# Hybrid HGRN2 and pooling block on eight cores: the input projection's copies at another place of SP's queue, and the second gate computed in the first stage

### What is the reference?

```python
mod = silu(c) @ w_ada + b_ada                       # (B, 6D): sh_a, sc_a, gt_a, sh_m, sc_m, gt_m
u = rmsnorm(h, norm_mix_w) * (1 + sc_a) + sh_a
q, f_logit, v, g, p = split(u @ w_in)               # 4 x 512 and the pooling value, 512
mix = concat(hgrn2(q, f_logit, v, g), pool(p)) @ w_out
h = h + gt_a * mix
u = rmsnorm(h, norm_mlp_w) * (1 + sc_m) + sh_m
h = h + gt_m * (square(relu(u @ w_up)) @ w_down)
out = rmsnorm(h, norm_final_w)
```

### What was edited?

First, SP issues the ten copies of w_in as soon as `proj["f", 1, 1]` is signalled, the second forget product of tile 1. Then come gst0 and bg1, and `gate_keep1` follows at once.

Second, the four pieces of the second gate leave the ring. They become numbers 20 to 23 of the w_ada pieces in the first stage, and land in four places of hidT where the pieces 16 to 18 and a piece of w_out have been used up. POOL's queue issues them ahead of the first piece of w_up. `mod_gate1` now takes one piece at a time. Two stand behind the second p product of tile 1, two behind the fourth. They write the banks 6 and 7. `gate_add1` moves with them on DVE, round `decays(1, 1)`, and the products v 2 and v 3 of tile 1, which use these banks next, wait for it.

Third, the first `down_` of tile 0 takes its banks in order and no longer waits for the gate. Number and size of all matmuls, transfers and additions are the same.

```diff
-                pieces += U + [("gate", 0, i) for i in range(4)]
+                pieces += U
...
-            return i if i < 8 else (0, 1, 2, 8, 9, 10, 11, 12, 0, 1, 2, 12)[i - 8]
+            return i if i < 8 else (0, 1, 2, 8, 9, 10, 11, 12, 0, 1, 2, 12, 0, 1, 2, 3)[i - 8]
...
+            def mod_gate1(i):
+                r, half, off = ada_at(i), (i - 20) // 2, i % 2 * 256
+                w.wait_ge(ada_l[r], ada_l[r][i])
+                w.wait_ge(silu_a, silu_a["g", 1, 2 + half])
...
+                    if (t, which) == (1, "v"):
+                        w.wait_ge(gate_d, gate_d[1, j - 2])
...
-                        if t == 0 and j < 2:
-                            w.wait_ge(gate_d, gate_d[1, j])
...
-            for j in range(4):
-                tok_(1, "p", j)
+            tok_(1, "p", 0)
+            tok_(1, "p", 1)
+            mod_gate1(20)
+            mod_gate1(21)
+            tok_(1, "p", 2)
+            tok_(1, "p", 3)
+            mod_gate1(22)
+            mod_gate1(23)
...
+            gate_add1(0)
             decays(1, 1)
+            gate_add1(1)
...
-                    w.wait_ge(adap, adap[i - 8 if i < 19 else 15])
+                    w.wait_ge(adap, adap[15 if i == 19 else i - 8 if i < 20 else min(i - 4, 18)])
+                if i == 23:
+                    w.wait_ge(outp, outp[0, 3, 1])
...
-            for i in range(16, 20):
+            for i in range(16, 24):
                 ada_(i)
...
+            w.wait_ge(proj, proj["f", 1, 1])
+            for n in range(first):
+                if pieces[n][0] == "win":
+                    keep(n)
             w.wait_ge(gate_d, gate_d[0, 1])
...
-            for n in range(first):
-                if pieces[n][0] == "win":
-                    keep(n)
+            gate_keep1()
...
-                if t == 0:
-                    loads(at("wup", t, 8), at("wdn", t, 3))
-                    gate_keep1()
-                    loads(at("wdn", t, 3), at("wdn", t, 9))
-                else:
-                    loads(at("wup", t, 8), at("wdn", t, 9))
+                loads(at("wup", t, 8), at("wdn", t, 9))
```

More of the change, by code:

```diff
@@ L277, in store_tile @@
         def store_tile(kind, pc):
-            return {"win": 0, "wout": 1, "gate": 0}.get(kind, 1 + pc % 2)
+            return {"win": 0, "wout": 1}.get(kind, 1 + pc % 2)
         def casted(p):
@@ L283, in stored @@
         def stored(p):
-            return p[0] != "gate" and p[1] == store_tile(p[0], p[2])
+            return p[1] == store_tile(p[0], p[2])
         def w_view(n, off, dims):
@@ L352, in mod_gate0 @@
                 m.then_inc(adap.mark(i), 1)
[L354 to L362, removed]
+            def mod_gate1(i):
+                r, half, off = ada_at(i), (i - 20) // 2, i % 2 * 256
+                w.wait_ge(ada_l[r], ada_l[r][i])
+                w.wait_ge(silu_a, silu_a["g", 1, 2 + half])
+                for k in range(8):
+                    m = e.matmul(V(pb[6 + half], off, [[1, 256]], n=4), lhsT=V(cact, k * 4, [[1, 4]]),
+                                 rhs=ada_view(i, k * 256, [[1, 256]]), start=k == 0, stop=k == 7, skip_group_check=True)
+                m.then_inc(adap.mark(i), 1)
             def norm_tr(which, t, kps=range(4)):
@@ L636, in down_ @@
                     i = e.matmul(pb[j][:], lhsT=V(hidT, k * TT + j * 128, [[1, 128]]), rhs=W4(n, k % 4), start=k == 0, stop=k == 31)
-                last = 1 if (t, hf, kq) == (0, 0, 0) else 3
-                if j == last or kq == 7:
+                if j == 3 or kq == 7:
                     i.then_inc(downp.mark(t, hf, kq, j), 1)
-                if j == last:
+                if j == 3:
                     release[n] = (downp, (t, hf, kq, j))
             def down_all(t, hf, kq):
-                for j in (2, 3, 0, 1) if (t, hf, kq) == (0, 0, 0) else range(4):
+                for j in range(4):
                     down_(t, hf, kq, j)
@@ L818, in tensor_program @@
                         up_(t, m + 6)
-                if t == 0:
-                    mod_gate1(0)
-                    mod_gate1(1)
                 down_all(t, 0, 0)
@@ L1445, in gate_add1 @@
             def gate_add1(half):
-                w.wait_ge(adap, adap["g", half, 1])
+                w.wait_ge(adap, adap[21 + 2 * half])
                 w.wait_ge(small_l["bg1"], 16)
-                tt_(V(gbc[1], half * 512, [[1, 512]], n=4), V(pb[half], 0, [[1, 512]], n=4), V(gbc[1], half * 512, [[1, 512]], n=4),
+                tt_(V(gbc[1], half * 512, [[1, 512]], n=4), V(pb[6 + half], 0, [[1, 512]], n=4), V(gbc[1], half * 512, [[1, 512]], n=4),
                     ALU.add).then_inc(gate_d.mark(1, half), 1)
@@ L1593, in vector_program @@
                         relu_(t, m + 5, m + 6)
-                if t == 0:
-                    gate_add1(0)
-                    gate_add1(1)
                 for c in range(12, 16):
@@ L1737, in cast_ @@
                     w.wait_ge(adap, adap[place[n] - 2 if place[n] < 10 else place[n] - 8])
-                s_ = wada_d.ap()[20 + pc] if kind == "gate" else src[kind].ap()[pc]
+                s_ = src[kind].ap()[pc]
                 e.dma_start(out=w_all(n), in_=s_).then_inc(w_land(n).mark(n), 16)
```

### What does the profiler show before the change?

One profiled execution on the slowest core, in us unless ns is written; L12 is line 12 of the kernel. 1 busy time (PEld: TensorE's weight loads), 2 busy tenths in 40 slices (PEclk: granted clock), 3 DMA queues, 4 the chain that ended last, 5 costly groups with the idle time before them and its releaser, 6 DMA issues.

```text
span 2839.4 us, 46959 instructions; the slowest of 8 cores (2812.1 to 2839.4 us)
## 1 busy us (share of the span) xinstructions
PE 2728.9 (96%) x15632; PEld 1322.9 (47%) x15632; DVE 1569.2 (55%) x3090; ACT 1469.7 (52%) x2577; POOL 452.2 (16%) x564
## 2 busy tenths in 40 slices
PE   4699899999999999999999999999999999999998
PEld 2354354454544445454444545444454544445443
DVE  3646455465665646566564656556465655656522
ACT  4645265473654637465463746546374554627341
POOL 2201014021110303011030301203030120303000
PEclk9788999999999999999999999999999999999999
DMA  9868889988656667564766757476565657666553
GB/s 176 144 134 146 182 191 231 216 220 250 218 181 214 211 181 242 159 230 169 213 215 178 249 153 232 169 221 206 179 234 172 217 183 228 201 178 215 158 181 107
DMA packets 267667, 552.64 MB, mean 195 GB/s; under 512 B 140444, under 2 KB 140700, under 8 KB 267432
## 3 DMA queue, kind: packets, MB, share of 16 engines
q1 hardware_dynamic: 223368, 390.52, 44.2%
q0 software_dynamic: 44064, 159.11, 23.4%
HBM read 525.63 MB, written 57.70 MB: 205 GB/s over the span
## 4 chain that ended last, share of the span: by engine, by line
PE 87%; DMA 6%; issue 3%; ACT 2%; DVE 2%; POOL 0%; ACTq 0%; DVEq 0%; SPq 0%; another core or an unknown queue 0%; POOLq 0%
PE pb L392 43%; PE pb L636 28%; PE pb L609 8%; PE pb L457 4%; DMA wsl<-w_down 3%; DMA hidT<-w_ada 1%; DMA wsl<-w_out 1%; PE pb L516 1%; PE pb L535 1%; ACT pb L943 1%; DMA wsl<-wout_s 1%; DMA wsl<-w_up 1%; PE pb L531 0%; PE pb L476 0%; PE pb L386 0%
## 5 line engine op out<-in xcount | busy, mean ns | idle before, releaser
L392 PE MATMUL pb<-u2T,wsl 128*128 128x512 bf16 x4192 | 958.3, 383 | 5.0 <-ACT u2T L1002 4.0
L636 PE MATMUL pb<-wsl,hidT 128*128 128x512 bf16 x4096 | 900.0, 380 | 9.7 <-DMA wsl<-w_down 9.1
L392 PEld LDWEIGHTS pb<-u2T,wsl 128*128 128x128 bf16 x4192 | 405.1, 98 | 482.0 <-issue 43.6
L636 PEld LDWEIGHTS pb<-wsl,hidT 128*128 128x128 bf16 x4096 | 397.9, 98 | 490.4 <-issue 24.2
L947 ACT ACTIVATE hidT<-pb 128x512 bf16<-128x512 f32 x512 | 302.0, 596 | 257.0 <-DVE pb L1223 232.3
L392 PE MATMUL pb<-ucT,wsl 128*128 128x512 bf16 x1888 | 428.4, 382 | 2.7 <-ACT vtok L911 2.7
L1219 DVE TENSOR_TENSOR pb<-pb,gbc 128x512 f32<-128x512 f32 x256 | 177.3, 697 | 377.9 <-PE pb L636 305.5
L1345 DVE SCALAR_TENSOR_TENSOR S<-S,decs,pb 128x128 f32<-128x128 f32 x1024 | 287.0, 343 | 59.0 <-PE pb L516 31.9
L1223 DVE TENSOR_SCALAR pb<-pb 128x512 f32<-128x512 f32 x256 | 178.0, 696 | 225.6 <-PE pb L392 225.5
L392 PEld LDWEIGHTS pb<-ucT,wsl 128*128 128x128 bf16 x1888 | 183.7, 98 | 217.8 <-issue 14.6
L1711 POOL DMA_DIRECT2D out<-xh x60 | 32.4, 542 | 1325.1 <-DVE xh L1421 1323.1
(11 more groups left out here) (184 smaller groups left out, 2420.1 us busy)
## 6 DMA issues: line engine op xcount, KB each, us to landing
wsl<-wup_s SPq DMA_DIRECT2D x216, 512.0 KB, 5.5
wsl<-wdn_s SPq DMA_DIRECT2D x216, 512.0 KB, 4.6
wsl<-win_s SPq DMA_DIRECT2D x140, 512.0 KB, 4.9
xh<-x POOLq DMA_DIRECT2D x64, 512.0 KB, 7.2
out<-xh POOLq DMA_DIRECT2D x60, 512.0 KB, 6.5
wsl<-wout_s SPq DMA_DIRECT2D x56, 512.0 KB, 3.9
wsl<-w_up POOLq DMA_DIRECT2D x40, 512.0 KB, 12.3
wsl<-w_down POOLq DMA_DIRECT2D x40, 512.0 KB, 15.1
```

Source lines behind the costliest of these rows:

```text
L392: i = e.matmul(pb[bank][:], lhsT=W8(n, k, off, 128), rhs=row(srcT, k), start=k == 0, stop=k == 7)
L636: i = e.matmul(pb[j][:], lhsT=V(hidT, k * TT + j * 128, [[1, 128]]), rhs=W4(n, k % 4), start=k == 0, stop=k == 31)
```

### How fast was the old version?

| | |
|---|---|
| median of 3 runs | 2827.67 us |
| the profiled execution's own time | 2840.96 us |
| its span, slowest core (core 4) | 2839.4 us |
| fastest core of it (core 2) | 2812.1 us |
| PE busy | 2728.9 us, 96% |
| DVE, ACT, POOL busy | 1569.2, 1469.7, 452.2 us |
| PE's share of the chain that ended last | 87% |
| DMA's share of that chain | 6% |

### Faster or slower?

New time over old: 0.9954, so close to no change.

| | before | after |
|---|---|---|
| median | 2827.28 us | 2815.93 us |
| undisturbed runs, median | 2827.2 us (4) | 2813.1 us (3) |
| profiled execution, own time | 2840.96 us | 2815.93 us |
| its slowest core | 2839.4 us (core 4) | 2814.4 us (core 0) |

In some executions of either kernel a whole die has a lower clock; such runs (2958.67 us before, 3152.09 and 3196.58 after) stand in the medians, and the ratio and the word undisturbed leave them out. The ratio is 0.9954, with a 95% interval of 0.994 to 0.9968, so 13.0 us less, between 9 and 17; the two medians of undisturbed runs lie 14.1 us apart. By the bound of 2% it is no change.

A forecast was written before the change was run, and what follows sets the result against it. PE, busy 96% of its span, was taken to be held up by a 7.98 us wait for the fourth w_out piece. 7.98 + 3.07 + 0.71 = 11.8 us off 2827.67 gave 2816, range 2805 to 2828.

The forecast's parts named there:

- The queue in front of the fourth w_out piece: POOL's queue before tile 1's out_: a burst delays the piece; with fewer transfers ahead it lands at 298.4, margin 2.9 us.
- The stall, 7.98 us: Tile 1's out_ on core 4: PE's wait for the fourth w_out piece, 7.98 us, taken to vanish entirely.
- more: Rival, chance 0.10: no core has the stretch at clock 0.81, full-clock cores gain more, 13 us, giving 2808.
- 3.07 us for the clock behind the stall: Tile 1's out_: the 52 matmuls after the wait run at clock 0.51, 14.29 us instead of 11.22; 3.07 us saved.
- The gate's matmuls, and 0.71 us of cover: 32 matmuls moved at unchanged cost; two groups cover PE's wait for DVE ahead of the fourth p product, saving 0.71 us.
- The gate's pieces: Four transfers moved to the first stage, through at 183.6, needed at 185 and 192; margin 8 us, cost 0.
- The copies, at cost 0 and with nothing gained by PE: Ten copies of 512 KB start at 129.5 in nearly idle engines, done by about 164; cost 0, no direct gain for PE.
- SP and DVE, at cost 0: gate_keep1, its broadcast and two DVE additions move to about 200; cost between 0 and 1.4 us, taken as 0.
- No reach: Rival, chance 0.07: the fourth w_out piece still lands as before, behind four loads of x; result 2826.
- given back: Rival, chance 0.20: waits for w_down grow by half, 4.5 us, or 3.8 us of stall stays; 2820 to 2821.
- waits for w_down above 9.1: Sign that the prediction is wrong: PE's waits for w_down between 310 and 600 us exceed 9.1 us.
- Slower: Rival, chance 0.07: denser PE load prolongs the stretch at clock 0.81 beyond 288; 190 us more costs 36 us, giving 2852.

The follow-up runs named there:

- before, profiled again: The kernel before, with no edit, profiled a second time on the second chip; one run without a ratio, mean wait for w_out 11.43 us.
- one-block kernel: The changed kernel with all four groups of the gate's matmuls behind the fourth p product, none between the second and third; ratio to before 0.995.
- copies only: The kernel before with only the ten copies of the w_in pieces moved ahead, behind the second forget product of tile 1; ratio 0.9996.
- both x edits: The changed kernel with x loads behind the fourth w_out piece in tile 0 and behind two w_down pieces in tile 1; ratio to before 0.9968.
- gate only: The changed kernel with the ten copies put back behind bg1, run on two chips; ratios to before 0.9963 and 0.9968.
- x behind w_out: The kernel before with the fourth w_out piece issued ahead of the four loads of x in tile 0; ratio 0.9971.

### Why the prediction came out as it did

2816.0 us was forecast; 2815.93 is the median and 2813.1 that of undisturbed runs, well inside 2805 to 2828, and within 2% as expected. That forecast and median agree to 0.1 us is luck, since the undisturbed runs reach from 2810.43 to 2815.93. The cause was right, and the sum of 11.8 us was somewhat small against 13.0 to 15.6 on three chips.

*The queue in front of the fourth w_out piece.* Right that it is what makes the piece late: taking the gate's entries out of the ring or the x loads from in front does nearly the same. Wrong was "made by a burst, and not a lasting lack of bandwidth". In an ordinary execution the engines are full from 200 to 300 us (before, profiled again), and the change also takes load out of this stretch: the gate's pieces and copies go to 130 to 175, where the earlier trace rows begin with 0.08, and on core 0 of the changed kernel's second profile the window 240 to 260 has 0.85 where before has 1.04. The rate was mis-sized. I took 3.37 us for each transfer, by counting 11 of them before the landing. The copies of w_out on SP's queue were left out: in before, profiled again, three of them land ahead of the piece. From 257.37 to 295.5 us there were 14 transfers, 2.7 us each, and some were in flight already at the start. After, third issue 258.99 to landing 274.7 is 15.7 us where 6.5 x 3.37 = 21.9 stood, 2.4 each. The ten copies took 24 us (131.4 to 155), also 2.4 each, and the x loads 2.2 to 2.4. So the margin was 7 us, not 2.9, and the bound of 3.8 us of stall wasn't touched. I had taken 0 because the followers are issued behind the piece; for SP's queue this reason was wrong, and it did no harm because the piece came early. By the Trainium skill (DMA: Bandwidth & Descriptors, Queues, rings and completion order) each DMA engine takes turns between the queues that have work for it. Before, the trace agrees: three copies landed 7.9 us after their issue and passed the piece, which took 30.8 us. After, they start at 273.15 and the piece has landed 1.6 us later, so there the rule was hardly in play. The count also names a remedy that no run tried: the three copies, held back until the piece has landed. At 2.4 us each that would be up to 7 us, as an estimate.

*The stall, 7.98 us.* Mis-sized, because the sum was made on core 4 in its stretch at 0.81. PE needs the piece later there, so it waits less. An ordinary execution of the first chip is taken to be like cores 2, 3, 6 and 7 of the first profile: stall 9.1, slower matmuls behind it 2.35 (15.95 us from first to last start less the stall, where 13.6 is the time without one), waits covered 1.67, 13.1 in all, and the ratio on that chip gives 13.0. On the second chip it is 11.43 + 2.43 + 1.67 = 15.5. On the third chip, where before has no profile, the spans of all cores, averaged over the undisturbed runs, fell from 2826.7 to 2811.4, by 15.3 us, and the ratio gives 15.6. The prediction had this number, 13 us, as its rival "more", and tied the case to the absence of the stretch, with 0.10. The absence is the rule, in ten of twelve profiles. The median shown beside the profiled execution, 13.3 us lower, had been the hint.

*3.07 us for the clock behind the stall.* The mechanism is right: without a stall, 64 matmuls take 13.98 us. The mean over ordinary executions is 2.4 us (below, its rows).

*The gate's matmuls, and 0.71 us of cover.* Right, and 1.67 us at full clock, shown by the one-block kernel.

*The gate's pieces.* Right at cost 0. On core 0 the first of the four was issued at 154.38 and landed 10.7 us later. The three others, issued at 165.03, landed 10.2 us later (median), at 175.2, 4.7 us ahead of the first use.

*The copies, at cost 0 and with nothing gained by PE.* Right for PE's waits in the copies alone; its times leave room for 1 to 2 us. Missed was that the other part of the change leans on them. With the gate's pieces in the first stage and the copies left where they were, PE waits 4.4 to 4.7 us for w_up, a wait that did not exist before. I had priced each part against the kernel before, never each part without the other.

*SP and DVE, at cost 0.* Right. PE's waits for DVE and ACT between 150 and 320 us are on core 0 of the changed kernel the same as on core 2 of before, without the two that the gate's matmuls cover.

*No reach, given back.* No core of the changed kernel waits for w_out in any of its three profiles. The marker "waits for w_down above 9.1" was true of three cores (13.0, 10.9, 9.9 us). It was no sign against the change, since the kernel before has 11.35 as a mean in an ordinary execution of the second chip. A give-back of up to 2 us on the first chip (6.6 to 8.66) is not ruled out; before has no profile there without the stretch.

*Slower.* Not seen. The stretch came again in one of the other profiles, on two cores and with the gate where it was before, and ended earlier than at 288. The run of 2836.8 us with both x edits has the moved gate and two cores at 0.977 and 0.980, with no profile to show where; so the change does not keep such losses away.

### What carries over to other kernels?

Where a stall for weights ends a stretch in which the DMA engines are full, ask for each transfer in front whether there is an idle stretch before its own due time, ahead of or behind the full one: one that can go there pays, one that only changes places with its neighbours moves the wait. Count the transfers of every queue, not only those ahead on the same one: left out, they make each of the others look dearer. Price each part of a change alone and also with the others left out, since an edit worth little by itself can be what makes room for the one that pays. Take the sum from cores whose clock in the stretch is that of most executions, and profile the old kernel a second time before a rise of some wait in the new one is called a cost.

### Of the hardware

What a stall of PE cost in clock did not grow with its length beyond 3 us. Stall in the `out_` block, and the time that the rest of its 64 matmuls then spread over, by core, from the runs gate only (both), x behind w_out, and before again:

```
stall us        time from first to last start, less the stall, us
0 to 1.8        13.6 to 13.8   (14 cores)
2.0             15.4
2.3             15.5
2.6             13.7
2.7             15.1
3.1 to 4.4      15.0, 15.5, 15.5, 16.4, 16.6, 16.7
10.5 to 12.8    15.1 to 16.4   (8 cores)
```

Without any loss it is 13.6 us. A stall of 3 to 4 us cost as much clock as one of 12, those below 2 us cost at most 0.2 us, and between 2.0 and 2.7 us both happened. So the last few us that are taken off a stall can be worth twice their length: the stall of 3.05 us on core 0 of x behind w_out cost another 3.1.

A stretch with a granted clock of 0.81 came in two of twelve profiles, on four cores and on two, from about 130 or 140 us on, and in copies only it ended between 220 and 240 us, while PE was as busy as before (its rows above). The Trainium skill (TensorE: Matmul & The Clock Gate, Seeing it yourself) has a limiter at 13/16, which agrees with 0.81. It says that it takes the whole die; here the trace differs, as two cores of a die had it and the other two ran at 1.00.
